# A decoder step on one core: cached pages copied into rows by offset ahead of the compression products

**Trace summary.** How to read it: one execution, slowest core, us unless ns; L and a number is a source line. 1 busy time by engine, 2 the same in 40 slices (tenths; PEclk the granted TensorE clock), 3 DMA queues, 4 the chain that set the end, 5 groups by cost and what they waited for, 6 DMA issues and landing times.

```text
span 2726.9 us, 51102 instructions
## 1 busy us (share of the span) xinstructions
PE 2686.1 (99%) x17907; PEld 2598.9 (95%) x17907; DVE 1351.2 (50%) x2139; ACT 1292.5 (47%) x1973; POOL 796.2 (29%) x818
## 2 busy tenths in 40 slices
PE   8999999999999999999999999999999999999998
PEld 8999899999999889999999999999999978879998
DVE  5545564454545223554554575544554444445543
ACT  5644455445533232653554335554663334445642
POOL 4322333223312101332333244331332111213331
PEclk9999999999999997999999999999999989999999
DMA  5444344444443112444444443444444621214442
GB/s 204 142 151 147 121 155 149 151 158 164 145 165 141 29 39 77 146 152 146 149 152 147 149 152 140 154 146 147 154 144 149 231 71 47 62 46 157 144 146 104
DMA packets 79605, 366.29 MB, mean 134 GB/s; under 512 B 10290, under 2 KB 35314, under 8 KB 42098
## 3 DMA queue, kind: packets, MB, share of 16 engines
q1 hardware_dynamic: 79362, 360.78, 37.5%
q10 hardware_dynamic: 144, 4.19, 0.4%
HBM read 361.98 MB, written 4.92 MB: 135 GB/s over the span
## 4 chain that ended last, share of the span: by engine, by line
PE 96%; POOL 1%; issue 1%; DVE 1%; SPq 1%; ACT 0%; DMA 0%; DVEq 0%; POOLq 0%; ACTq 0%
PE bank L350 80%; PE bank L1017 9%; PE bank L1267 1%; PE bank L1764 1%; PE bank L1751 1%; PE bank L1819 0%; PE bank L1807 0%; PE bank L1059 0%; POOL ssum L524 0%; PE bank L1786 0%; POOL sq L521 0%; PE bank L1321 0%; PE bank L1832 0%; PE bank L1790 0%; SPq L1001 0%
## 5 line engine op out<-in xcount | busy, mean ns | idle before, releaser
L350 PE MATMUL bank<-x_hi,w_hi 128*128 128x320 f32 x3336 | 1038.4, 311 | 7.8 <-DVE w_lo L332 7.8
L350 PE MATMUL bank<-x_hi,w_lo 128*128 128x320 f32 x3336 | 1032.8, 310 | 0.0
L350 PE MATMUL bank<-x_lo,w_hi 128*128 128x320 f32 x3336 | 1032.8, 310 | 0.0
L323 ACT ACTIVATE w_hi<-w_raw 128x1024 fp32r<-128x1024 f32 (+1 forms) x641 | 657.7, 1036 | 755.2 <-PE bank L350 711.9
L332 DVE TENSOR_TENSOR w_lo<-w_raw,w_hi 128x1024 fp32r<-128x1024 f32 (+1 forms) x641 | 836.5, 1340 | 256.8 <-ACT w_hi L323 256.7
L350 PEld LDWEIGHTS bank<-x_hi,w_hi 128*128 128x128 f32 x3336 | 628.1, 188 | 10.5 <-DVE w_lo L332 8.3
L350 PEld LDWEIGHTS bank<-x_hi,w_lo 128*128 128x128 f32 x3336 | 628.1, 188 | 1.3
L350 PEld LDWEIGHTS bank<-x_lo,w_hi 128*128 128x128 f32 x3336 | 628.0, 188 | 0.0
L350 PE MATMUL bank<-h_hi,w_hi 128*128 128x320 f32 x1664 | 518.0, 311 | 6.4 <-POOL h_lo L818 4.8
L350 PE MATMUL bank<-h_hi,w_lo 128*128 128x320 f32 x1664 | 516.5, 310 | 0.0
L350 PE MATMUL bank<-h_lo,w_hi 128*128 128x320 f32 x1664 | 516.4, 310 | 0.0
(11 more groups left out here) (295 smaller groups left out, 1968.2 us busy)
## 6 DMA issues: line engine op xcount, KB each, us to landing
w_raw<-stream SPq DMA_DIRECT2D x289, 1024.0 KB, 4.8
w_raw<-stream SPq DMA_DIRECT2D x32, 768.0 KB, 4.2
page_slot<-pool_cmp SPq DMA_DIRECT2D x128, 64.0 KB, 1.8
n_sel<-pool_sel SPq DMA_DIRECT2D x64, 128.0 KB, 2.1
w_new<-cmp_w ACTq DMA_DIRECT2D x1, 4096.0 KB, 16.3
w_k<-cmp_w SPq DMA_DIRECT2D x8, 256.0 KB, 4.9
w_v<-cmp_w SPq DMA_DIRECT2D x1, 2048.0 KB, 7.3
const<-const SPq DMA_DIRECT2D x1, 1468.5 KB, 12.9
```

Of the source, the lines that this page charges most:

```text
L323: act.activation(w_hi[:, (2 * n + half) % HALVES, 0:k, :], raw[:, n % RAW, 0:k, P * half:P * half + P], ACT.Copy).then_inc(hi_ready, 2 if ...
L350: mm = pe.matmul(acc, w[:, s, kk, :], a[:, k0 + kk, :], start=(first and kk == 0 and w is w_hi and a is act_hi), stop=(last and kk == k - ...
```

**Timings so far.**

| | before |
|---|---|
| median of 3 runs | 2727.99 us (2724.97 to 2728.92) |
| the profiled execution | 2728.74 us, span 2726.9 us |
| TensorE busy | 2686.1 us, 99% of the span |
| VectorE, ScalarE, GpSimd busy | 1351.2, 1292.5, 796.2 us |
| granted TensorE clock, mean | 0.984 |
| compression products, keys | x512, mean 416 ns, busy 130.3 us |
| compression products, values | x512, mean 415 ns, busy 131.3 us |

**Computes.**

```python
def _nsa_compress(kf, w1, pe, w2):
    ...
    sub = kf[:, :n_sub * NSA_CMP_STRIDE].reshape(b, n_sub, NSA_CMP_STRIDE, g, d)
    hid = 0.0
    for m in range(n_parts):
        rows = slice(m * NSA_CMP_STRIDE, (m + 1) * NSA_CMP_STRIDE)
        part = jnp.einsum('bnpgd,pdh->bngh', sub + pe[rows][:, None, :], w1[rows])
        hid = hid + part[:, m:m + n_cmp]
    return jax.nn.gelu(hid) @ w2
...
past = cache_nsa_kv[page_table].reshape(b_s, past_len, 4, NSA_KV_HEADS, HEAD_DIM)
...
return _rmsnorm(x, w['final_norm_g']), states
```

**Patch.** GpSimd copies the 8 pages of a sequence, once they have landed, into a second tile (`by_row`, two buffers), in which the columns of one offset are neighbours; the products read that tile. Page slots and the order of page loads change with it, and GpSimd's rounds are unrolled. In the fourth mixer the 8 parts hold 2, 4, 5, 1, 4, 3, 2 and 11 products instead of 4 each. The rest of the constants is loaded in 10 pieces between the first weight chunks. The final norm sums its squares per token, takes root and reciprocal on 3 columns, and spreads the result over the partitions with a diagonal matrix.

```diff
+CONST_PIECES = 10
+EVEN = tuple(range(0, 33, 4))
+UNEVEN = (0, 2, 6, 11, 12, 16, 19, 21, 32)
...
+            if n0 == 0:
+                with sp.Fori(0, CONST_PIECES) as i:
+                    for c in range(2):
+                        sp_chunk(sp, RAW + c, i, 2)
+                    at = bass.ds(FIRST + REST * i, REST)
+                    sp.dma_start(const[:, at], A["const"][:, at]).then_inc(rest_landed, 16)
+                return
...
+        def relay(pool, slot, b):
+            src = page_slot[slot][:, :, :].rearrange("p r (g n k) -> p g k r n", g=2, k=N_SUB)
+            dst = by_row[b % 2][:, :, :].rearrange("p k (g r n) -> p g k r n", g=2, r=NPAGES)
+            for grp in range(2):
+                moved = pool.tensor_copy(dst[:, grp], src[:, grp])
+            moved.then_inc(relaid, 1)
-        def compress(pe, out, w1, slot, part):
-            per = 4 * N_SUB // PARTS
-            for m in range(per * part, per * part + per):
+        def compress(pe, out, w1, b, part, bounds):
+            for m in range(bounds[part], bounds[part + 1]):
                 ht, c, k = m // (2 * N_SUB), m // N_SUB % 2, m % N_SUB
-                subs = slot[:, :, :].rearrange("p r (g n k) -> p k g r n", g=2, k=N_SUB)[:, k]
                 mm = pe.matmul(out[:, 256 * ht + 1 - c:256 * ht + 1 - c + P], w1[:, N_SUB * c + k, P * ht:P * ht + P],
-                               subs, start=(c == 0 and k == 0), stop=(k == N_SUB - 1),
+                               by_row[b][:, k, :], start=(c == 0 and k == 0), stop=(k == N_SUB - 1),
...
         def sp_nsa_first(sp):
-            sp_pages(sp, 0, 1, 1)
-            sp.wait_ge(key_made, 7)
-            sp_pages(sp, 1, 1, 0)
+            sp.wait_ge(key_made, NB)
+            sp_pages(sp, 0, 1, 0)
         def sp_nsa_load(sp):
+            sp.wait_ge(nhid_turned, 2)
+            sp_pages(sp, 1, 1, 7)
...
+        def values_of(sp, b):
+            sp.wait_ge(relaid, NB + b)
+            sp_pages(sp, b, 1, 7)
...
+            def relay_next(V, u, r, k):
+                if not (isinstance(r, int) and r == NB - 1):
+                    pool.wait_ge(page_landed[7], 16 * NPAGES * (r + 1))
+                    if not (isinstance(r, int) and r == 0):
+                        pool.wait_ge(value_made, r)
+                    pool.wait_ge(relaid, NB + 1)
+                    relay(pool, 7, (k + 1) % 2)
...
         def pe_final(pe):
+            pe.wait_ge(last_squared, 1)
+            for c, (at, w) in enumerate(TOKENS):
+                for part in (ssum, sq_last):
+                    mm = pe.matmul(bank[4][0:w, c:c + 1], part[:, at:at + w], cst("ones")[:, 0:1], start=part is ssum, stop=part is sq_last)
+            mm.then_inc(tok_summed, 1)
...
+            for at, w in TOKENS:
+                mm = pe.matmul(bank[5][:, at:at + w], cst("ones")[0:w, :], r_diag[0:w, at:at + w], start=True, stop=True)
+            mm.then_inc(rstd_spread, 1)
         def dve_final(dve):
-            dve_rstd(dve, final_norm)
+            dve.reciprocal(rstd_tok[:, 0:2], std_tok[:, 0:2]).then_inc(tok_rstd, 1)
...
+            for m in range(0, KT, 2):
+                dve.tensor_tensor(y[:, m:m + 2, :], y[:, m:m + 2, :], spread, ALU.mult).then_inc(y_ready, 2)
```

More of the change, by code:

```diff
@@ L91, in const_tables @@
         parts.append(a.astype(np.float32))
+    parts.append(np.zeros((P, (cols["ident"][0] - at) % CONST_PIECES), np.float32))
     return np.concatenate(parts, 1), cols
@@ L103 @@
 FIRST = COLS["ident"][0]
+REST = (CONST.shape[1] - FIRST) // CONST_PIECES
 N_SUB = PAGE // 16
@@ L106 @@
 PARTS = 8
+PAST_AT = 12800
+EVEN = tuple(range(0, 33, 4))
+UNEVEN = (0, 2, 6, 11, 12, 16, 19, 21, 32)
 CUBIC = 0.044715 ** 0.5
@@ L306, in sp_stream @@
                 return
-            peel = RAW if n0 == 0 else 0
-            with sp.Fori(0, (chunks - peel) // 2) as i:
+            if n0 == 0:
[5 more added lines that the diff above has]
+                return
+            with sp.Fori(0, chunks // 2) as i:
                 for c in range(2):
-                    sp_chunk(sp, n0 + peel + c, i, 2)
+                    sp_chunk(sp, n0 + c, i, 2)
             if chunks % 2:
@@ L430, in body @@
             def body(i, c):
-                if c % 3 == 2 and not final:
+                if c % 3 == 2:
                     for f in range(2):
@@ L434, in body @@
                         act.wait_ge(evacuated, g0 + m + 1 + 4 * i)
-                        act_x_hi(act, norm, m + 4 * i)
+                        if final:
+                            at = m + 4 * i
+                            act.activation(y[:, at, :], x[:, at, :], ACT.Copy, scale=gains[:, norm, at:at + 1]).then_inc(xhi_ready, 1)
+                        else:
+                            act_x_hi(act, norm, m + 4 * i)
                 if not final or n0 + c + RAW + 6 * i < n_chunks:
@@ L494, in body @@
                         dve_add_x(dve, n0 + c, g0 + m, m + 4 * i, 0.5, i, 6)
+                        if final and m + 4 * i == KT - 1:
+                            dve.wait_ge(evacuated, g0 + KT)
+                            dve.tensor_tensor(sq_last[:, :], x[:, KT - 1, :], x[:, KT - 1, :], ALU.mult).then_inc(last_squared, 1)
                     for f in range(2 * (not final)):
@@ L545, in pool_out @@
             pool_clear_ssum(pool, norm)
-            with pool.Fori(0, KT) as m:
+            with pool.Fori(0, KT - (norm == final_norm)) as m:
                 pool.wait_ge(evacuated, g0 + 1 + m)
@@ L573, in pool_x_in @@
                     pool_square(pool, 0, m)
+        y = nc.alloc_sbuf_tensor_at("y", [P, KT, T], F32, offset=BASE + XH_AT)
+        sq_last, r_diag = up[:, 0, :], up[:, 1, :]
+        std_tok, rstd_tok = h[:, 0, 0:3], h[:, 1, 0:3]
+        last_squared = sem("last_squared")
+        tok_summed = sem("tok_summed")
+        tok_std = sem("tok_std")
+        tok_rstd = sem("tok_rstd")
+        diag_ready = sem("diag_ready")
+        rstd_spread = sem("rstd_spread")
+        TOKENS = ((0, P), (P, P), (2 * P, NS_TOK))
@@ L575, in pe_final @@
         def pe_final(pe):
-            pe.wait_ge(ssum_step, 17 * final_norm + 17)
+            for _ in range(4):
+                pe.matmul(bank[7][:, 0:P], cst("ones"), cst("ones"), start=True, stop=True)
+            pe.wait_ge(ssum_step, 17 * final_norm + 15)
+            pe.wait_ge(last_squared, 1)
             pe.wait_ge(std_ready, final_norm)
-            pe.matmul(bank[4][:, 0:T], cst("ones"), ssum[:, :], start=True, stop=True).then_inc(stat_ready, 1)
-        def dve_final(dve):
-            dve_rstd(dve, final_norm)
[L583 to L586, removed]
+            for c, (at, w) in enumerate(TOKENS):
+                for part in (ssum, sq_last):
+                    mm = pe.matmul(bank[4][0:w, c:c + 1], part[:, at:at + w], cst("ones")[:, 0:1], start=part is ssum, stop=part is sq_last)
@@ new lines, in pe_final, with act_final @@
+            mm.then_inc(tok_summed, 1)
+            for _ in range(4):
+                pe.matmul(bank[7][:, 0:P], cst("ones"), cst("ones"), start=True, stop=True)
+            pe.wait_ge(diag_ready, 2)
+            for at, w in TOKENS:
+                mm = pe.matmul(bank[5][:, at:at + w], cst("ones")[0:w, :], r_diag[0:w, at:at + w], start=True, stop=True)
+            mm.then_inc(rstd_spread, 1)
+        def act_final(act):
+            act.wait_ge(tok_summed, 1)
+            act.activation(std_tok[:, 0:2], bank[4][:, 0:2], ACT.Sqrt, bias=cst("eps"), scale=1.0 / D).then_inc(tok_std, 1)
+            act.activation(std_tok[0:NS_TOK, 2:3], bank[4][0:NS_TOK, 2:3], ACT.Sqrt, bias=cst("eps")[0:NS_TOK, :], scale=1.0 / D)\
+                .then_inc(tok_std, 1)
@@ new lines, in dve_final @@
+        def dve_final(dve):
+            dve.wait_ge(tok_std, 2)
+            dve.reciprocal(rstd_tok[:, 0:2], std_tok[:, 0:2]).then_inc(tok_rstd, 1)
+            dve.reciprocal(rstd_tok[0:NS_TOK, 2:3], std_tok[0:NS_TOK, 2:3]).then_inc(tok_rstd, 1)
+            dve.wait_ge(tok_rstd, 1)
+            eye = cst("ident").rearrange("p (c t) -> p c t", c=1).broadcast_to([P, 2, P])
+            of_token = rstd_tok[:, 0:2].rearrange("p (c t) -> p c t", t=1).broadcast_to([P, 2, P])
+            dve.tensor_tensor(r_diag[:, 0:2 * P].rearrange("p (c t) -> p c t", c=2), eye, of_token, ALU.mult).then_inc(diag_ready, 1)
+            dve.wait_ge(tok_rstd, 2)
+            dve.tensor_scalar(r_diag[0:NS_TOK, 2 * P:T], cst("ident")[0:NS_TOK, 0:NS_TOK], rstd_tok[0:NS_TOK, 2:3], None, ALU.mult)\
+                .then_inc(diag_ready, 1)
+            dve.wait_ge(xhi_ready, KT * final_norm + KT)
+            dve.wait_ge(rstd_spread, 1)
+            spread = bank[5][:, 0:T].rearrange("p (m t) -> p m t", m=1).broadcast_to([P, 2, T])
+            for m in range(0, KT, 2):
+                dve.tensor_tensor(y[:, m:m + 2, :], y[:, m:m + 2, :], spread, ALU.mult).then_inc(y_ready, 2)
@@ L985, in program @@
         page_slot += [across(f"page_slot{2 + i}", [P, NPAGES, P]) for i in range(5)]
```

(100 more changed lines are left out.)

**Effect.** The edit saved 4.7% of the run time.

| | before | after |
|---|---|---|
| median | 2728.45 us (4 runs, 2724.97 to 2731.3) | 2598.86 us (4 runs, 2598.18 to 2600.73) |
| ratio | | 0.9527, 95% interval 0.951 to 0.9543 |
| span of the profiled execution | 2726.9 us | 2596.3 us (execution 2598.18 us) |
| full round of the second mixer | 19.59 us | 11.92 us |
| full round of the fourth mixer | 28.94 us | 21.30 us |

The kernel is 129.6 us faster (2728.45 - 2598.86), 6.1 us more than the lower end of the range allowed. The round of the fourth mixer is here taken from one selected-page score to the next (2254.10 to 2283.04 us in the trace before).

A forecast was written before the change was run, and what follows sets the result against it. The prediction took TensorE, never pausing in the two attention mixers, to bound the kernel. Savings of 99 + 8 - 7 + 4 + 2 = 106 us gave 2622 us, range 2605 to 2655 us.

The forecast's parts named there:

- 14 full rounds, pauses taken off: Second and fourth mixers: cheaper compression products save 7.1 us per round, 99 us over 14, less 7 us for pauses.
- first sequence of each mixer: Start of each attention mixer: its compression is partly on the path too, about 4 us each, 8 us saved.
- wait ahead of the fourth mixer, start: Page loads moved behind the fourth mixer's first chunks should end the second wait for w_lo, saving 3.7 us.
- final norm: Kernel end: drops a 2.16 us reciprocal but adds a second trip through TensorE, net about 2 us saved.
- That TensorE alone sets the round: Full rounds of both mixers: TensorE busy end to end, 19.59 and 28.90 us, other engines at most 13.7 us.
- half of the compression's time would go: Each round's 64 compression instructions: from 0.233 us each to 0.122 us, 7.1 us less per round.
- the cost of the copy: GpSimd: two copies of 512 elements per partition and round, estimated 2 to 3 us, with room for them.
- a floor set by the weights: Compression products after the copy: 0.122 us each, from 1.95/16 us for single-column products with the same weights.
- The deduction of 0.5 us for pauses in each round: Full rounds: with half the fill gone, some softmax-chain waits should show, costing 0.5 us per round, 7 us.
- The start was forecast to give nothing: Kernel start: loading the constants in pieces moves no wait that TensorE has, so no saving was counted.
- The route to a slower kernel: Shortened rounds: pausing TensorE granted clock 0.55, rounds about 22.7 and 39.6 us, kernel near 2815 us; slower 0.04.

**Why the direction was right and the size was not.**

The main cause of the 129.6 us is the rate of the compression products. At columns 8 floats apart one instruction goes out every 0.2325 us, at neighbouring columns every 0.1116 us, and TensorE, which never paused in these rounds, passed the whole of it on: with neighbouring columns alone, without the copy and without anything else of the change, the kernel took 2609.15 us (ratio 0.9564, 0.9546 to 0.9583); with everything of the change but this, it took 2719.76 us (ratio 0.9967). The saving forecast was 106 us and came out near 25 us short: most of that, 15 us, lies in the full rounds, where the new rate was taken too slow and pauses were taken off that did not come.

The Trainium skill, "SBUF — State Buffer", section "Specifications (TRN2)", has SBUF in lines of 16 bytes, of which each needs two hits or more for full bandwidth. By that rule the runs agree on all four distances: at 4 and 8 bytes a line is hit at least twice and the round takes 11.92 and 12.06 us; at 16 and 32 bytes it is hit once and the round takes 19.22 and 19.60 us. These are four times of a round of the second mixer; no run shows the lines themselves.

Point by point, with the span of 2726.9 us against 2596.3 us; a measured term is by how much a stage became shorter:

| term | predicted us | measured us |
|---|---|---|
| 14 full rounds, pauses taken off | 99 - 7 = 92 | 7 x 7.67 + 7 x 7.64 = 107.2 |
| first sequence of each mixer | 8 | 6.3 + 7.4 = 13.7 |
| wait ahead of the fourth mixer, start | 4 | 6.2 + 1.0 = 7.2 |
| final norm | 2 | 2.7 |
| last rounds of the two mixers | none | 1.4 - 1.6 = -0.2 |
| sum | 106 | 130.6 |

- That TensorE alone sets the round, and that half of the compression's time would go: right. So was the cost of the copy, two to three microseconds on GpSimd with room for it: the median copy takes 1.11 us, two in a round.
- The rate after the change was mis-sized. The prediction took 0.122 us, a floor set by the weights, from 16 one-column products whose piece in the chain is 1.95 us long. That length runs to the end of the last of them, when the next product had already started. From the start of the first to the start of the next kind of product it was 1022.64 - 1020.83 = 1.81 us, 0.113 us each. With 0.113 in place of 0.122 the 14 rounds come out near 107 us. A saving of 0.111 was stated where 0.121 was measured; over 14 x 64 instructions that is 9 us.
- The deduction of 0.5 us for pauses in each round, 7 us, failed. No full round pauses. In the second mixer the chains had room even with equal parts. In the fourth they would not have had it quite: with the parts back at 4 products each a round took 22.02 us in place of 21.30 us and the kernel 2604.51 us. The resized parts hid just that loss; the forecast named them and still took it off.
- The first sequence of each mixer was taken at half its worth. All of its products stand on TensorE's path ahead of the first round, so 2 x 7.7 us went, and only 1.8 us was lost again, most of it at the start of the second mixer's first round: there the wait for GpSimd's staging grew from 1.6 to 2.2 us, and the 8 products behind it ran at the lower clock. These are they and the next kind of product, before and then after:

```profile
883.91 2.23 PE L1017 MATMUL bank<-page_slot,w_k 128*128 128x128 f32 x8
885.96 0.61 PE L1307 MATMUL bank<-const,at_p 128*128 128x128 f32 x2
...
875.64 2.05 PE L1086 MATMUL bank<-by_row,w_k 128*128 128x128 f32 x8
877.48 0.64 PE L1379 MATMUL bank<-const,at_p 128*128 128x128 f32 x2
```

In both stretches the granted clock is 0.50. The 8 products took 885.96 - 883.91 = 2.05 us before, against 1.86 us at full clock, and 877.48 - 875.64 = 1.84 us after, against 0.89 us. At the lower clock neighbouring columns gained 0.2 us in place of 1.0 us.

- The wait ahead of the fourth mixer was worth more than its 3.7 us. In the trace before, TensorE was granted the lower clock after the pause: its products of 320 columns went out every 0.27 us in place of 0.15 us, and the stretch of 31 us around it shows a granted clock of 0.89; in the trace after, the stretch there shows 1.00. Together 6.2 us. With neighbouring columns alone the wait stayed (3.6 us), and with everything but them it was gone. So the rest of the change ended it, as forecast; that it was the order of the page loads is likely, but no run varies that alone.
- The start was forecast to give nothing, and gave about 1.0 us. The constants in pieces stand there, but no run varies them alone, so the cause stays open.
- The route to a slower kernel, a lower granted clock in the shortened rounds, did not happen: the clock is 1.00 in the full rounds of both mixers. In the last round of the second mixer, which showed 0.55 before, it is 0.57, and the drop came one part of 16 products later (1.84 us in place of 3.21 us for it).
- In the last round of the fourth mixer the clock did fall, behind a wait of 2.4 us that stands in both traces: a granted clock of 0.91 after, against 1.00 before, and 1.6 us lost. From that wait to the next weight product it is 8.8 us after and 7.2 us before. With GpSimd copying the pages as they lie, so that the products are as slow as before, it is 8.7 us too, so the faster products are not needed for the drop; why the trace before has none stays open.

The stretches around the pause ahead of the fourth mixer and in its last round, before (the first two) and after (the last two):

```profile
2129.00:2160.00 31.00, 27.32 (x168) 26.74 (x167) 18.85 (x25) 11.80 (x13) 6.35 (x7) 0.89 0.80 317
2434.74:2452.03 17.29, 13.51 (x146) 11.41 (x142) 6.49 (x25) 8.36 (x27) 3.90 (x6) 1.00 0.21 66
...
2060.00:2092.00 32.00, 32.00 (x217) 31.68 (x216) 19.55 (x26) 12.04 (x13) 9.24 (x9) 1.00 0.75 290
2306.00:2324.00 18.00, 14.30 (x145) 12.31 (x144) 6.05 (x23) 7.13 (x23) 3.62 (x5) 0.91 0.18 60
```

**What to carry to other kernels.**

Where TensorE is busy from end to end, read the rate of each kind of product (start to start, divided by their number), and compare it with another of the same size; a rate of half asks for the layout of what it reads. Here fp32 columns up to 8 bytes apart were read at full rate and 16 bytes apart at half, and a copy on an engine with room gave it back. A load that puts two neighbours side by side might do as well; no run tried it. When the filling of pauses gets cheaper, sort it anew by the waits, but price what that saves by the waits that a run with equal parts shows (0.7 us of a round here).

**What the runs showed that was not expected.**

The loss comes in almost at once: a round of the second mixer takes 11.92, 12.06, 19.22 and 19.60 us at distances of 1, 2, 4 and 8 floats.

Nor is it a fixed share of the rate: at TensorE's lower clock it almost goes. Eight products with columns 8 floats apart took 2.05 us at a granted clock of 0.50 and take 1.86 us at 1.00; with neighbouring columns it is 1.84 us and 0.89 us. So where the lower clock was granted, the layout was worth little.

GpSimd's copy is quicker in order too: 512 elements that it reads 8 floats apart take 1.11 us, and 512 that it reads and writes as they lie 0.61 us (medians). The pattern that it writes changes with it, so how much is due to the reads is not shown. And removing a pause of 3.7 us gave 6.2 us, as the lower clock that followed it went too.
